# The last combine of an expert layer by half columns, with an earlier one-hot turn, squares by half rows and a shorter Newton step

**Profile.** One profiled execution on the slowest core, in us unless ns is written; L12 is line 12 of the kernel. 1 busy time (PEld: TensorE's weight loads), 2 busy tenths in 40 slices (PEclk: granted clock), 3 DMA queues, 4 the chain that ended last, 5 costly groups with the idle time before them and its releaser, 6 DMA issues.

```text
span 1005.2 us, 11153 instructions
## 1 busy us (share of the span) xinstructions
PE 832.9 (83%) x4194; PEld 452.1 (45%) x4194; DVE 401.4 (40%) x1032; ACT 154.7 (15%) x239; POOL 166.2 (17%) x331
## 2 busy tenths in 40 slices
PE   3987999986999999899998957576695769898784
PEld 2653566633666567567455413123141324242321
DVE  4539886568884732111157512022120204131124
ACT  3120122452125221000032000000000000000001
POOL 1286863614830210000000000000000000000000
PEclk9998998896997999999997978789797979898998
DMA  8530331322413130423938999999999999999992
GB/s 260 201 101 34 134 99 60 126 65 83 127 31 126 30 145 14 174 87 108 353 149 334 431 430 425 427 427 431 427 427 427 426 427 427 427 428 428 427 410 76
DMA packets 67470, 255.52 MB, mean 254 GB/s; under 512 B 13540, under 2 KB 31576, under 8 KB 56536
## 3 DMA queue, kind: packets, MB, share of 16 engines
q1 hardware_dynamic: 51208, 246.74, 61.0%
q10 hardware_dynamic: 16208, 8.05, 2.9%
HBM read 248.61 MB, written 6.18 MB: 253 GB/s over the span
## 4 chain that ended last, share of the span: by engine, by line
PE 58%; DMA 30%; DVE 7%; issue 2%; SPq 1%; ACT 1%; POOL 0%; DVEq 0%; ACTq 0%; PEldq 0%
PE bank L584 26%; DMA arena<-in_w_exp_up_dram 10%; DMA arena<-in_w_exp_gate_dram 10%; DMA arena<-in_w_exp_down_dram 9%; PE bank L821 8%; PE bank L698 3%; PE bank L838 3%; PE bank L577 2%; PE bank L666 2%; PE bank L599 2%; PE bank L648 1%; PE bank L609 1%; PE bank L610 1%; PE bank L804 1%; DMA arena<-in_w_branch_a_dram 1%
## 5 line engine op out<-in xcount | busy, mean ns | idle before, releaser
L584 PE MATMUL bank<-arena 128*128 128x320 f32 x960 | 283.0, 455 | 7.4 <-DMA arena<-in_w_branch_a_dram 4.1
L584 PEld LDWEIGHTS bank<-arena 128*128 128x128 f32 x960 | 189.3, 200 | 98.1 <-issue 26.9
L821 PE MATMUL bank<-arena 128*32 128x512 f32 x1152 | 154.9, 699 | 92.8 <-DMA arena<-in_w_exp_gate_dram 66.6
L821 PEld LDWEIGHTS bank<-arena 128*32 128x32 f32 x1152 | 44.8, 126 | 195.9 <-issue 194.2
L1849 DVE TENSOR_TENSOR arena<-bank,arena 128x512 f32<-128x512 f32 (+1 forms) x54 | 37.3, 691 | 225.6 <-PE bank L804 224.6
L838 PE MATMUL bank<-arena 128*32 128x512 f32 x576 | 67.1, 618 | 12.6 <-DMA arena<-in_w_exp_down_dram 9.2
L791 PE MATMUL bank<-arena 128*128 128x128 f32 (+1 forms) x384 | 68.2, 308 | 0.0
L791 PEld LDWEIGHTS bank<-arena 128*128 128x128 f32 (+1 forms) x384 | 52.2, 188 | 21.2 <-issue 6.7
L838 PEld LDWEIGHTS bank<-arena 128*32 128x32 f32 x576 | 19.8, 113 | 53.9 <-issue 43.9
L804 PE MATMUL bank<-arena 128*128 128x512 f32 (+1 forms) x108 | 42.4, 609 | 0.9 <-ACT arena L1174 0.9
L1891 DVE TENSOR_TENSOR arena<-bank,arena 128x512 f32<-128x512 f32 x9 | 9.5, 1058 | 80.0 <-issue 80.0
(11 more groups left out here) (360 smaller groups left out, 911.7 us busy)
## 6 DMA issues: line engine op xcount, KB each, us to landing
arena<-in_w_exp_gate_dram SPq DMA_DIRECT2D x32, 2048.0 KB, 22.0
arena<-in_w_exp_up_dram SPq DMA_DIRECT2D x32, 2048.0 KB, 23.1
arena<-in_w_exp_down_dram SPq DMA_DIRECT2D x29, 2048.0 KB, 20.1
arena<-in_w_in_dram SPq DMA_DIRECT2D x13, 2048.0 KB, 8.7
arena<-in_w_exp_down_dram SPq DMA_DIRECT2D x12, 512.0 KB, 18.8
out_hg_s_dram<-arena ACTq DMA_DIRECT2D x8, 512.0 KB, 3.2
arena<-in_w_glu_dram SPq DMA_DIRECT2D x2, 2048.0 KB, 7.9
arena<-in_w_branch_a_dram SPq DMA_DIRECT2D x2, 2048.0 KB, 8.8
```

Source lines behind the costliest of these rows:

```text
L584: last = mm(bank(st, NT), w[:, k, j * P:(j + 1) * P], act[:, k, :], start=k == 0, stop=k == kt - 1)
L821: last = mm(ps[b][g * CAP:(g + 1) * CAP, :], xT[:, k, g * CAP:(g + 1) * CAP], w, start=k == 0, stop=k == KD - 1)
```

**Timings so far.**

- median of 3 runs: 1005.46 us (1003.68 to 1010.54)
- profiled execution: 1007.23 us, its span 1005.2 us
- PE busy: 832.9 us (83%)
- DVE busy: 401.4 us (40%)
- ACT busy: 154.7 us (15%)
- DMA: 255.52 MB, mean 254 GB/s
- mean granted TensorE clock: 0.909
- chain that ended last: PE 58%, DMA 30%, DVE 7%, issue 2%, SPq 1%, ACT 1%

**Task.**

```python
def rmsnorm(x, g):
    return x * lax.rsqrt(jnp.mean(x * x, axis=-1, keepdims=True) + RMS_EPS) * g

mix, ... = token_mixer(h, ...)        # its first step is rmsnorm(h, norm_mix_g) @ w_in
h = h + mix
h = h + hier_moe(rmsnorm(h, norm_ffn_g), ...)
# hier_moe: for every expert e, with combine nonzero for two experts of a token:
#   hid = silu(t @ w_gate[e]) * (t @ w_up[e])
#   y   = y + combine[:, e:e + 1] * (hid @ w_down[e])
y = rmsnorm(h, norm_final_g)
```

**Modification.** The last pass has its own combine. The one-hot matrix is turned ahead of the last piece of the down weights, and ScalarE copies it to `wpT` then. A new semaphore `y_half` is raised when the first half of the last down product is complete, and ScalarE copies that half while TensorE works on the other. The six shares go into banks 0, 2, 1, 3 and 4 (the last two side by side in bank 4), in the order of `LAST_ORDER`, each waiting only for the half it reads, and no share waits for an add. ScalarE squares half a row at a time, after each add, into `ssh`; VectorE adds the two half sums. In `rsqrt_rows` a Newton step has three operations instead of four, at every call.

```diff
 SHARE_AFTER = [0, 0, 0, 1, 2, 2]
+LAST_ORDER = [0, 2, 1, 3, 4, 5]
+LAST_SHARE = [(0, 0), (2, 0), (1, 0), (3, 0), (4, 0), (4, NS_TOK)]
+LAST_SHARED = [1, 2, 3, 4, 6, 6]
...
         topi = part(141.125, 3 * 8, "p (t e) -> p t e", t=3).bitcast(U32)
+        ssh = part(137.75, 6, "p (h t) -> p h t", h=2)
         topf = part(141.25, 3 * 2, "p (t e) -> p t e", t=3)
...
                  "pick_done", "xT_done", "sel_done", "on_done", "f_done", "q_done", "fin_sum",
-                 "fin_done", "y_out", "dve", "pool", "act", "ov_w", "ov_ss", "ov_p", "ids_ready",
+                 "fin_done", "y_out", "dve", "pool", "act", "ov_w", "ov_ss", "ov_p", "ids_ready", "y_half",
                  "ov_g", "ov_u", "ov_dn",
...
-            def share(c):
+            def share(c, where=SHARE):
                 t0, n = TOK[c // 2]
-                b, r = SHARE[c]
+                b, r = where[c]
                 return mm(ps[b][r:r + n, :], wpT[:, t0:t0 + n], yrow[:, c % 2, :], start=True, stop=True)
...
                     if parts:
+                        if k == KE - 1:
+                            pe.wait_ge(S["wpick_done"], q + 1)
+                            turn_wpick().then_inc(S["wpT_ready"], 1)
                         piece = landed(q, first + k, NEXP[q])
...
                                 last.then_inc(used[slots[i]], 1)
+                        if parts and h == 0 and k == KE - 1:
+                            last.then_inc(S["y_half"], 1)
                     if parts:
                         last.then_inc(used[piece], 1)
+
+            def last_shares():
+
+                pe.wait_ge(S["wpT_done"], NQ)
+                for n, c in enumerate(LAST_ORDER):
+                    pe.wait_ge(S["y_copied"], 2 * NQ - 1 + c % 2)
+                    share(c, LAST_SHARE).then_inc(S["shared"], 1)
...
-                pe.wait_ge(S["wpick_done"], q + 1)
-                turn_wpick().then_inc(S["wpT_ready"], 1)
-            shares(NQ - 1)
+                if q + 1 < NQ:
+                    pe.wait_ge(S["wpick_done"], q + 1)
+                    turn_wpick().then_inc(S["wpT_ready"], 1)
+            last_shares()
             n_ov = pe.value_load(ovi[0:1, OVN:OVN + 1], min_val=0, max_val=OV)
...
                 nc.scalar.copy(hidT[:, :, :], ps[4][:, :].rearrange("p (k s) -> p k s", k=KE)).then_inc(S["hidT_done"], 1)
+                if q == NQ - 1:
+                    act.wait_ge(S["wpT_ready"], q + 1)
+                    nc.scalar.copy(wpT, ps[5][:, 0:NT]).then_inc(S["wpT_done"], 1)
+                    act.wait_ge(S["y_half"], 1)
+                    nc.scalar.copy(yrow[:, 0, :], ps[6][:, :]).then_inc(S["y_copied"], 1)
                 s, turn = chunk_slot(q, NCHUNK[q] - 1)
                 act.wait_ge(used[s], USED[s] + turn + 1)
-                for h in range(2):
+                for h in range(q == NQ - 1, 2):
                     nc.scalar.copy(yrow[:, h, :], ps[6 + h][:, :]).then_inc(S["y_copied"], 1)
-                act.wait_ge(S["wpT_ready"], q + 1)
-                nc.scalar.copy(wpT, ps[5][:, 0:NT]).then_inc(S["wpT_done"], 1)
-            def squares(name, first):
-                for i, (t0, n) in enumerate(TOK):
-                    act.wait_ge(S[name], first + (2 * i if name == "added" else 0))
-                    if name != "added":
-                        act.wait_ge(S["ss2"], 7)
-                    if i:
-                        act.wait_ge(S["ss2" if name == "added" else "ov_ss"], (4 if name == "added" else 0) + i)
-                    ac(junk_x[0:n, :], h2[0:n, i, :], ACT.Square, accum_out=ss[0:n, i:i + 1]).then_inc(
-                        S["ss2" if name == "added" else "ov_ss"], 1)
-
-            squares("added", 6 * (NQ - 1) + 2)
+                if q + 1 < NQ:
+                    act.wait_ge(S["wpT_ready"], q + 1)
+                    nc.scalar.copy(wpT, ps[5][:, 0:NT]).then_inc(S["wpT_done"], 1)
+            def half_squares(done, first, added):
+
+                for n, c in enumerate(LAST_ORDER):
+                    rows, i, h = TOK[c // 2][1], c // 2, c % 2
+                    act.wait_ge(*added(n))
+                    if n:
+                        act.wait_ge(S[done], first + n)
+                    ac(junk_x[0:rows, 0:512], h2[0:rows, i, 512 * h:512 * (h + 1)], ACT.Square,
+                       accum_out=ssh[0:rows, h, i:i + 1]).then_inc(S[done], 1)
+
+            half_squares("ss2", 4, lambda n: (S["added"], 6 * (NQ - 1) + n + 1))
             act.wait_ge(S["slots"], 1)
...
                         nc.scalar.copy(yrow[0:CAP, h, :], ps[6 + h][0:CAP, :]).then_inc(S["y_copied"], 1)
-                squares("fin_sum", 1)
+                act.wait_ge(S["ss2"], 10)
+                half_squares("ov_ss", 0, lambda n: (S["fin_sum"], 1))
...
                     link(TT(w, y, y, ALU.mult))
-                    link(TT(w, w, ms, ALU.mult))
-                    link(TS(w, w, -0.5, 1.5, ALU.mult, ALU.add))
-                    link(TT(y, y, w, ALU.mult))
+                    link(STT(w, w, -0.5, ms, ALU.mult, ALU.mult))
+                    link(STT(y, w, 1.5, y, ALU.add, ALU.mult))
                 return y
...
-            def add_share(c, name):
+            def add_share(c, name, where=SHARE):
                 t0, n = TOK[c // 2]
-                b, r = SHARE[c]
+                b, r = where[c]
                 hv = h2[0:n, c // 2, 512 * (c % 2):512 * (c % 2 + 1)]
...
                     overflow()
-            add_shares(NQ - 1)
+            v_.memset(ssh[:, :, :], 1.0)
+            for n, c in enumerate(LAST_ORDER):
+                dve.wait_ge(S["shared"], 6 * (NQ - 1) + LAST_SHARED[n])
+                add_share(c, "added", LAST_SHARE)
+            dve.wait_ge(S["added"], 6 * NQ)
...
             with dve.If(n_ov > 0):
-                dve.wait_ge(S["ss2"], 7)
+                dve.wait_ge(S["ss2"], 10)
                 v_.memset(wpick[:, :, CAP:P], 0.0)
...
                 dve.sem_inc(S["fin_sum"], 1)
-                dve.wait_ge(S["ov_ss"], 3)
+                dve.wait_ge(S["ov_ss"], 6)
             cnt[0], name[0] = 0, "dve_end"
-            dve.wait_ge(S["ss2"], 7)
+            dve.wait_ge(S["ss2"], 10)
+            link(TT(ss[:, 0:3], ssh[:, 0, :], ssh[:, 1, :], ALU.add))
             rsqrt_rows(0, P, 3)
```

**Estimate beforehand.** The prediction took the projections as bound by TensorE and the end as released by the last down transfer. End 2.5 us plus start 1.8 made 4.3, counted as 3.9, from 1005.46 to 1001.6 us, range 998.0 to 1006.0.

**After the run.** The edit saved 0.55% of the run time.

| | before | after |
|---|---|---|
| median | 1006.99 us (11 runs, 1003.66 to 1011.3) | 1000.53 us (11 runs, 999.71 to 1003.75) |
| profiled execution, its span | 1007.23 us, 1005.2 us | 1002.55 us, 1000.3 us |
| mean granted TensorE clock | 0.909 | 0.908 |
| VectorE instructions | 1032 | 1022 |

The ratio is 0.9945, 95% interval 0.9925 to 0.9966: about 5.5 us faster, between 3.4 and 7.6 (ratio times 1006.99). Against the 1005.46 us that the forecast of 1001.6 started from, the ratio gives 999.9.

What follows compares the result with a forecast made beforehand.

Steps and rivals of the forecast that it cites:

- That the start reaches the end: Three square-root calls ahead of the projections each lose three links, 1.8 us; most expected to reach the end, waits may absorb it.
- The shares 1.4 us sooner, the adds 1.6: Behind the last down piece: early one-hot turn and half copy start shares 1.4 us sooner; adds end 1.6 us sooner.
- The half-row square, 0.5 us less: At the end, after the adds: a half-row square should need 0.5 us less than the 1.06 us one.
- The Newton step at the end, 0.4 us less with the new sum: Last square-root call: of fifteen linked 0.2 us operations three go and the sum of two halves comes, 0.4 us less.
- The feared slower end: Projections: an earlier start shifts which stretches run at the lower clock, some 7 us, giving 1008; slower by over 1%: 0.03.

**Why the prediction was right, and where its terms were not.**

**The main cause.** The kernel got faster in two places that nothing hides, by 1.7 us at its start and by 2.1 us behind the last weight transfer. At the start, three square-root calls on VectorE stand in series ahead of the first projection; a Newton step of three operations instead of four takes out nine of 0.19 us, and the third tile's transposes start at 17.56 us instead of 19.49, of which 1.67 us is the shorter step and 0.26 an input transfer that happened to land earlier. Behind the last piece of down weights the kernel took 20.91 us before and 18.82 after. With the short step put alone into the kernel before, the ratio was 0.9967 (0.9948 to 0.9986). With the last stage's changes alone, the step of the three calls at the start left as it was, it was 0.9968 (0.9949 to 0.9987). Their product is 0.9935; both hold the short step of the last call, 0.6 us, and without counting it twice it is 0.9941, beside the 0.9945 (0.9925 to 0.9966) of the whole change.

**That the start reaches the end.** The prediction counted 1.8 us there and expected that most would be passed on. The two traces seemed to speak against it: of 1.93 us at 19 us only 0.25 was left at 72 us (71.96 before, 71.71 after). Of that loss, 1.05 us came in the first 32 projection products, 10.33 us before and 11.38 after; no run shows why. By 331 us 1.73 was there again, for a stretch of sixteen products near 325 us took 6.01 us before, at a granted clock of 0.75, and 4.50 after, at 1.00. Single traces don't answer this. The kernel with only the end changed, with its three calls at the start made longer, to 45 operations more than in the changed kernel, gave 1011.84 us, ratio 1.0051 (1.0032 to 1.0069), where passing all of it on would give 1.0049 and absorbing it 0.9979; against that kernel with its calls as they were, the last down piece came 6.44 us later for a start 6.75 us later. The transfers of expert weights do not absorb it: from the first gate product, which came at 544.30 before and at 541.46 after, to the last down piece the two traces have 439.99 and 440.02 us.

**The shares 1.4 us sooner, the adds 1.6.** The mechanism was right, and the 1.6 came out partly by luck. The shares moved from 3.45 to 1.86 us behind the last piece's start, and the last add from 9.64 to 8.05 us behind it: 1.59 us. With the first half copied only when the whole product was done, the shares started at 2.73 us; so the half copy is 0.87 us of it. The other 0.72 is the one-hot's copy, now done while TensorE waits for the last transfer (0.34), and the second half's copy, which the first share no longer waits for (0.48), less 0.1 by which the share followed its copy later in that run. The prediction named the one-hot's turn as well; before, it ran beside the copies and cost nothing. No run takes the early turn back alone. The prediction's own marks, 986.26 against 987.74, give 1.48 and not 1.4, and it came from there to 1.6 because it let four full-width shares take 3.44 us. They took 3.63 before and 3.62 after (987.74 to 991.37, 983.34 to 986.96), and the free banks added nothing that shows: from the first share to the end of the last add it was 6.19 us before and 6.19 after. So the gain of the adds is that of the shares' start.

**The half-row square, 0.5 us less.** This step failed. It was that the last square, of half a row, ends sooner after the last add and lets VectorE go on. The square did get shorter, 0.63 us instead of 1.06. But from the end of the last add to the next operation of VectorE it was 1.21 us before and 1.16 after. The prediction looked at ScalarE only, and missed what VectorE itself has to do there: load the count of overflow tiles into a register and branch on it. To the next operation that takes 1.13 us (989.56 to 990.69). Before, the branch was over by 995.0, ahead of the end of ScalarE's read at 995.12, and so was not seen (duration in ns, start in us):

```profile
L1900 DVEq COMPARE_BRANCH  x1: 72/72/72, 994.9 to 994.9; - x1
```

After the change it is what ends last, and VectorE goes on 0.33 us behind ScalarE. With the load moved ahead of the adds the 1.16 us became 0.87, and ScalarE's read released the next operation again. With squares of whole rows in the changed kernel the first operation of the square root came 1.21 us behind the last add, against 1.36 with half rows and the sum that they need. The half rows were worth nothing; with the load out of the way the sum of the halves started 0.87 us behind the last add, 0.34 less than 1.21 and not 0.5, and the sum takes 0.2 of that back.

**The Newton step at the end, 0.4 us less with the new sum.** Right: from the first operation on the sums to the scaling it was 3.01 us (995.14 to 998.15) and is 2.59 (990.69 to 993.28). The Trainium skill, page "VectorE: DVE Perf Modes", section "Rules for kernel authors", says of chained operations to reduce their count and not their semaphores, and not to fuse for performance. The trace agrees on the count. On fusing it differs: two operations put into one `scalar_tensor_tensor` took the 0.2 us of a single one, and that is what cut the count.

**The sum.** 1.6 + 0.4 and nothing for the squares make 2.0 against 2.09 in the traces; with 1.7 at the start it is 3.8 us, where the prediction counted 3.9. That the two are so near is luck: its terms came to 4.3, and it took 0.4 off for waits that might absorb the start. The start was passed on, and what was missing was the half-row square. The time measured, 5.5 us, is larger, with an interval (3.4 to 7.6) that holds 3.8. Traces of the same code differ by that much: the changed kernel and three variants with the same code up to the last stage have their first gate product at 539.07, 540.89, 541.46 and 542.49 us. Part of it goes with the clock: the sixteen products near 325 us took 4.50 us in the changed kernel, at a granted clock of 1.00, and 6.01 at 0.75 with whole-row squares at its end. Whether the change also makes such stretches rarer on average was not shown; the intervals don't tell 3.8 from 5.5.

**The feared slower end.** That an earlier start would cost clock and give 1008 did not come: none of eleven runs was above 1003.75, and the mean granted clock of the two traces was 0.909 before and 0.908 after.

**What to carry to other kernels.**

Serial stretches at the two ends of a kernel, ahead of the first large product and behind the last transfer, are passed on nearly whole (6.44 of 6.75 us here); a chain of tiny VectorE operations there costs 0.2 us each, and its code may be called from both ends. Before an operation on one engine is shortened, look at what the waiting engine has in its own queue between its last work and the wait, register loads and branches too: the wait that ends last hides them. When two traces differ by less than traces of the same code do, lengthen the suspected stretch several times over and see whether the end follows.

**What the runs showed of the hardware.**

- A register load with its branch took 1.13 us on VectorE's queue (989.56 to 990.69); the load's two large pieces in the chain are 0.54 and 0.22 us, and 0.16 passes between the branch and the next operation. In the kernel with the longer start it took 1.50 us (997.26 to 998.76), with 0.52 instead of 0.16 behind the branch, and its last stage was 19.22 us instead of 18.76 with the same code in it.
- A square with its sum took 0.63 us for 512 columns and 1.06 for 1024, and each a read of 0.19 besides. The read overlaps the end of its square: from the start of one to the end of the other it was 0.72 us and 1.15. Two halves back to back took 1.54 (988.64 to 990.18, in the kernel with the load moved), 0.39 more than a whole row.
- The kernel before spread over 7.7 us in 29 runs (1003.51 to 1011.25) while eight traces, of eight kernels, have 439.87 to 440.39 us from the first gate product to the last down piece. Most of what differs between traces lies ahead of the expert stage.
